# A decoder layer on eight cores: first projection in four pairs of transfers, later weights in pieces, extra dense products, early preparations

## The diff under test

The transposed input and the first weight (`kv1`) come in four pairs of transfers, and TensorE multiplies each pair's two slices as it lands, for both halves of the tokens, among the sums of squares, which are added in twos on DVE first. The first half of `k` 0 goes ahead of `rcol`, its weight ahead of the constants, and `k` 1 ahead of `gcol` and `gb`. The later weights come in pieces of 512 to 524 KB, at most four of them under way. Eight jobs (`FILLED`) begin with a 512-column product that nobody reads, written to their bank ahead of their waits. The selection matrices, zeros and casts of the routing are made in `own` and `v1` 1; `outg` is multiplied into Z early, and the square and sum after `og` are one instruction.

```diff
-    jobs = [("ssq",), ("kv1", 0), ("rcol",), ("kv1", 1), ("k", 0), ("gcol",), ("gb", 0), ("gb", 1), ("k", 1), ("kx", 0), ("kvv", 0),
+    jobs = [("ssq",), ("kv1", 0), ("kv1", 1), ("rcol",), ("k", 0), ("k", 1), ("gcol",), ("gb", 0), ("gb", 1), ("kx", 0), ("kvv", 0),
...
+FILLED = ("w5", "p5", "w6", "p6", "r1", "x", "r0", "og")
+AHEAD = 4
+for name, n in (("own", 8), ("gq", 4), ("w1_0", 4), ("w1_1", 4), ("wout", 8), ("wq_1", 8), ("wq_0", 8)):
+    PIECES[name] = (at, n)
+    at += n
...
-            half = DC + DC // 2 * S
-            sp.dma_start(XG[:, 0:half], dram["xt"][:, 0:half]).then_inc(xt_in[0], 16)
-            sp.dma_start(XG[:, half:], dram["xt"][:, half:]).then_inc(xt_in[1], 16)
-            sp.dma_start(flat(KVW[1]), dram["kv1"]).then_inc(kv_in[1], 16)
+            for i in range(4):
+                lo, hi = (DC + i * PAIR * S if i else 0), DC + (i + 1) * PAIR * S
+                sp.dma_start(XG[:, lo:hi], dram["xt"][:, lo:hi]).then_inc(xt_in[i], 16)
+                cols = slice(i * PAIR * KV1W, (i + 1) * PAIR * KV1W)
+                sp.dma_start(flat(KVW[1])[:, cols], dram["kv1"][:, cols]).then_inc(kv1_in[i], 16)
+            sp.dma_start(flat(GK[0]), dram["gk"][0]).then_inc(gk_in[0], 16)
...
-            sp.dma_start(OWNWT.rearrange("p c j n -> p (c j n)"), dram["own"]).then_inc(load_in["own"], 16)
-            sp.dma_start(flat(GQW), dram["gq"]).then_inc(load_in["gq"], 16)
+            def pieces(name, dst, src):
+                first, n = PIECES[name]
+                width = src.shape[-1] // n
+                for i in range(n):
+                    k = first + i
+                    if k >= AHEAD:
+                        sp.wait_ge(piece_in[k % AHEAD], 16 * (k // AHEAD))
+                    cols = slice(i * width, (i + 1) * width)
+                    sp.dma_start(dst[:, cols], src[:, cols]).then_inc(piece_in[k % AHEAD], 16)
+            pieces("own", OWNWT.rearrange("p c j n -> p (c j n)"), dram["own"])
+            pieces("gq", flat(GQW), dram["gq"])
...
+            def kv1_pair(b, t, i):
+                pe.wait_ge(s["ht_ready"], PAIR * (i + 1))
+                pe.wait_ge(kv1_in[i], 16)
+                for c in range(PAIR * i, PAIR * (i + 1)):
+                    last = mm(b[:, 0:KV1W], HT[:, c, t * P:(t + 1) * P], KVW[1][:, c], start=c == 0, stop=c == DC - 1)
+                return last
+            def fill(b):
+                mm(b, ONES, C[:, 0:512], start=True, stop=True)
...
                 b = begin(*job)
+                if kind in FILLED:
+                    fill(b)
                 if kind == "ssq":
                     pe.wait_ge(s["ones_ready"], 1)
                     warm(b, 13)
-                    for c in range(DC):
-                        pe.wait_ge(s["xsq_ready"], 1 + c // (DC // 2))
-                        last = mm(b[:, 0:S], ONES, SQX[:, c], start=c == 0, stop=c == DC - 1)
-                    end(last)
+                    for i in range(3):
+                        for t in range(NT):
+                            kv1_pair(bank("kv1", t), t, i)
+                        for n in ((), (0,), (1, 2))[i]:
+                            pe.wait_ge(s["xsum_ready"], n + 1)
+                            mm(b[:, 0:S], ONES, SQX[:, PAIR * n], start=n == 0, stop=False)
+                    pe.wait_ge(s["xsum_ready"], 4)
+                    end(mm(b[:, 0:S], ONES, SQX[:, PAIR * 3], start=False, stop=True))
+                elif kind == "kv1":
+                    end(kv1_pair(b, T, 3))
                 elif kind == "rcol":
+                    k_half(bank("k", 0), 0, 0)
                     pe.wait_ge(s["rstd_ready"], 1)
...
-                    link(v.tensor_tensor(OG2, OG, OG, ALU.mult))
-                    link(v.tensor_reduce(gr, OG2, AX.X, ALU.add))
+                    link(v.scalar_tensor_tensor(OG2, OG, 1.0, OG, ALU.mult, ALU.mult, accum_out=gr))
                     v.tensor_scalar(gr, gr, 1.0 / GD, EPS, ALU.mult, ALU.add).then_inc(s["og_mean"], 1)
                     dve.wait_ge(s["og_rstd"], 1)
-                    link(v.scalar_tensor_tensor(OG, OG, gr, param("outg"), ALU.mult, ALU.mult))
-                    dve.wait_ge(s["z_ready"], 1)
-                    v.tensor_tensor(OG, OG, Z, ALU.mult).then_inc(s["oc_gdn"], 1)
+                    v.scalar_tensor_tensor(OG, OG, gr, Z, ALU.mult, ALU.mult).then_inc(s["oc_gdn"], 1)
...
+                    v.tensor_tensor(Z, Z, param("outg"), ALU.mult)
```

More of the change, by code:

```diff
@@ L177 @@
 JOB = {j: n for n, j in enumerate(JOBS)}
-TAKEN = [JOBS[0], JOBS[2], JOBS[1], *JOBS[3:]]
+TAKEN = [JOBS[0], JOBS[3], JOBS[1], JOBS[2], *JOBS[4:]]
+PAIR = DC // 4
 HALF = P // 2
+FILLED = ("w5", "p5", "w6", "p6", "r1", "x", "r0", "og")
 A0, B0 = 0, DC * 2 * GW
@@ L189 @@
 RING = W_COLS // D
+AHEAD = 4
+PIECES, at = {}, 0
+for name, n in (("own", 8), ("gq", 4), ("w1_0", 4), ("w1_1", 4), ("wout", 8), ("wq_1", 8), ("wq_0", 8)):
+    PIECES[name] = (at, n)
+    at += n
 CHUNK = 8
@@ L227, in build @@
         MHALF, EPSC = sb("MHALF", 1), sb("EPSC", 1)
+        SELB, IOTA = sb("SELB", OWN, BF16), sb("IOTA", TOPK, BF16)
+        ZE, ZG = (sb(n, HH * 3 * TOPK).rearrange("p (f n) -> p f n", f=HH) for n in ("ZE", "ZG"))
         PS = ctx.enter_context(nc.psum_tensor("PS", [P, BANKS, 512], F32))
@@ L248, in build @@
         SQX = take(DC * S).rearrange("p (c t) -> p c t", c=DC)
+        HT_AT = top[0]
         HT = take(DC * S).rearrange("p (c t) -> p c t", c=DC)
@@ L324, in build @@
         HB = take(D // 2).bitcast(BF16)
-        SELB = take(OWN // 2).bitcast(BF16)
-        SELX = take(PAIRS * P // 2).bitcast(BF16).rearrange("p (n m) -> p n m", n=PAIRS)
-        QRY = take(512)
         QRYT = take(512).rearrange("p (b n) -> p b n", b=4)
@@ L332, in build @@
         KIF = take(2 * TOPK).bitcast(BF16).rearrange("p (h f k) -> p h f k", h=HH, f=2)
-        CAND = take(HH * TOPK * TOPK).rearrange("p (h a b) -> p h a b", h=HH, a=TOPK)
         RES = take(HH * TOPK).rearrange("p (h k) -> p h k", h=HH)
@@ L336, in build @@
         POSU = take(2 * HH * TOPK).bitcast(U32).rearrange("p (f n) -> p f n", f=2)
-        EQ = take(HH * TOPK * TOPK).bitcast(BF16).rearrange("p (f n a) -> p f n a", f=2, a=TOPK)
-        IOTA = take(TOPK // 2).bitcast(BF16)
         IDX = take(2 * HH * TOPK).rearrange("p (f n) -> p f n", f=2)
-        ZE, ZG = (take(HH * 3 * TOPK).rearrange("p (f n) -> p f n", f=HH) for _ in range(2))
         EROW = take(OWN).bitcast(U32)
@@ L345, in build @@
         DOTS, GELU = take(OWN), take(OWN)
+        assert top[0] <= HT_AT
+        top[0] = HT_AT
+        SELX = take(PAIRS * P // 2).bitcast(BF16).rearrange("p (n m) -> p n m", n=PAIRS)
         COEFZ = take(OWN * OWN).rearrange("p (t n) -> p t n", t=OWN)
+        CAND = take(HH * TOPK * TOPK).rearrange("p (h a b) -> p h a b", h=HH, a=TOPK)
+        EQ = take(HH * TOPK * TOPK).bitcast(BF16).rearrange("p (f n a) -> p f n a", f=2, a=TOPK)
+        QRY = take(512)
         JUNK = [take(D) for _ in range(2)]
@@ L349, in build @@
         YOUT = take(YW)
-        loads = "first params consts local own gq x fg subk wout".split()
+        loads = "first params consts local x fg subk".split()
         load_in = {n: sem(f"{n}_in") for n in loads}
-        xt_in, kv_in, w1_in, wq_in = ([sem(f"{n}_in{i}") for i in range(2)] for n in ("xt", "kv", "w1", "wq"))
-        gk_in = [sem(f"gk_in{i}") for i in range(4)]
+        piece_in = [sem(f"piece_in{i}") for i in range(AHEAD)]
+        gk_in, xt_in, kv1_in = ([sem(f"{n}_in{i}") for i in range(4)] for n in ("gk", "xt", "kv1"))
+        kv0_in = sem("kv0_in")
         ps_full = sem("ps_full")
@@ L360, in build @@
         dve_link, pool_link, act_link = sem("dve_link"), sem("pool_link"), sem("act_link")
-        names = ("ones_ready xsq_ready ht_ready rstd_ready kcv_ready vscale_ready xf_ready idx_ready gates_ready z_zero selx_ready split_low qp_zero softplus_in softplus_out exp_misc beta_ready g_ready "
+        names = ("ones_ready xsq_ready xsum_ready ht_ready rstd_ready kcv_ready vscale_ready xf_ready idx_ready gates_ready z_zero selx_ready split_low qp_zero softplus_in softplus_out exp_misc beta_ready g_ready "
                  "egs_ready bg_ready eg_ready darg_ready dexp_ready conv_ready silu_ready norms_ready l2_ready "
@@ L383, in evacuated, with landed @@
             eng.wait_ge(ps_free[n % BANKS], n // BANKS + 1)
+        def landed(eng, name):
+            until = sum(PIECES[name])
+            for r in range(AHEAD):
+                n = (until - r + AHEAD - 1) // AHEAD
+                if n > 0:
+                    eng.wait_ge(piece_in[r], 16 * n)
         def bank(*job):
@@ L400, in _ @@
         def _(sp):
-            half = DC + DC // 2 * S
-            sp.dma_start(XG[:, 0:half], dram["xt"][:, 0:half]).then_inc(xt_in[0], 16)
-            sp.dma_start(XG[:, half:], dram["xt"][:, half:]).then_inc(xt_in[1], 16)
             def flat(a):
                 return a.rearrange("p c n -> p (c n)")
```

(79 more changed lines are left out.)

## The computation

```python
h = _rmsnorm(x, attn_norm[l])
proj = h @ w_in[l]                     # 256 tokens x 1024, float32
...
o_a = _nsa(q_a, kc, vc, ks_, vs_, kw, vw, gate_a, ...)    # sparse attention
o_b = _gdn(qkv_b, z_b, a_b, b_b, ...)  # gated DeltaNet: conv, silu, triangular solve, rmsnorm(o, gain) * silu(z)
x = x + jnp.concatenate([o_a, o_b], axis=-1) @ w_out[l]
x = x + _peer(_rmsnorm(x, ffn_norm[l]), ...)

def _peer(h, w_query, subkeys, u_tab, v_tab):
    qry = (hf @ w_query).reshape(T, PEER_HEADS, 2, PEER_DKEY // 2)
    v1, i1 = lax.top_k(s1, PEER_TOPK)      # s1, s2: queries against 128 subkeys each
    v2, i2 = lax.top_k(s2, PEER_TOPK)
    ...
    top_s, top_pos = lax.top_k(cand, PEER_TOPK)
    act = jax.nn.gelu(jnp.einsum('td,thkd->thk', xb, u_tab[eb]))
    out = jnp.einsum('thk,thkd->td', gate * act, v_tab[eb])
```

## Where the time went without the edit

| | before |
|---|---|
| time, median of 3 runs | 268.84 us (267.52 to 269.95) |
| span of the profiled execution, slowest core | 266.7 us |
| spans of the eight cores | 259.1 to 266.7 us |
| PE, DVE, ACT, POOL busy | 187.6, 128.1, 43.1, 76.9 us |
| moved by DMA | 67.51 MB, of which gathers 33.56 MB |
| chain that ended last, by engine | PE 40%, POOL 13%, issue 12%, DVE 11%, another core or unknown queue 10%, DMA 10% |

### One profiled run, no edit

One profiled execution on the slowest core, in us unless ns is written; L12 is line 12 of the kernel. 1 busy time (PEld: TensorE's weight loads), 2 busy tenths in 40 slices (PEclk: granted clock), 3 DMA queues, 4 the chain that ended last, 5 costly groups with the idle time before them and its releaser, 6 DMA issues.

```text
span 266.7 us, 4607 instructions; the slowest of 8 cores (259.1 to 266.7 us)
## 1 busy us (share of the span) xinstructions
PE 187.6 (70%) x1857; PEld 120.1 (45%) x1857; DVE 128.1 (48%) x409; ACT 43.1 (16%) x100; POOL 76.9 (29%) x93
## 2 busy tenths in 40 slices
PE   8899999996966994899897100000598649965863
PEld 8689989873734682798464100000111001222520
DVE  1403867965590745623218783100499679900000
ACT  3435152230010076310012100200000000000000
POOL 3000002210100022000007077775177747745000
PEclk9999999999895997555699855555555555579979
DMA  7999999978594089980000169999999999999971
GB/s 191 333 349 343 328 354 323 334 251 315 167 305 167 2 267 318 332 349 2 0 2 9 25 197 274 324 336 345 317 336 318 332 338 314 340 323 329 315 271 51
DMA packets 13124, 67.51 MB, mean 253 GB/s; under 512 B 1584, under 2 KB 2608, under 8 KB 11440
## 3 DMA queue, kind: packets, MB, share of 16 engines
q0 software_dynamic: 9216, 33.56, 38.4%
q1 hardware_dynamic: 3888, 33.67, 38.0%
HBM read 66.90 MB, written 0.13 MB: 251 GB/s over the span
## 4 chain that ended last, share of the span: by engine, by line
PE 40%; POOL 13%; issue 12%; DVE 11%; another core or an unknown queue 10%; DMA 10%; ACT 3%; POOLq 0%; SPq 0%; DVEq 0%
POOL W L543 13%; PE PS L615 8%; PE PS L607 8%; DMA W<-in_v,E 7%; PE PS L599 3%; DMA E<-in_xt 2%; PE PS L836 2%; PE PS L621 2%; DVE E L1119 2%; PE PS L564 2%; DVE E L1084 1%; PE PS L854 1%; PE PS L628 1%; PE PS L820 1%
## 5 line engine op out<-in xcount | busy, mean ns | idle before, releaser
L890 PE MATMUL PS<-E 96*128 96x512 bf16 x64 | 32.5, 621 | 27.3 <-DVE E L1475 19.0
L1513 DVE SCALAR_TENSOR_TENSOR E<-W,PS 128x1024 f32<-128x1024 f32 x32 | 37.0, 1215 | 5.6 <-issue 4.3
L543 POOL DMA_INDIRECT W<-in_u,E x32 | 30.2, 945 | 22.5 <-issue 8.9
L543 POOL DMA_INDIRECT W<-in_v,E x32 | 30.0, 936 | 15.5 <-issue 12.4
L899 PE MATMUL PS<-W,E 128*32 128x256 f32 x256 | 23.4, 451 | 10.2 <-issue 5.1
L890 PEld LDWEIGHTS PS<-E 96*128 96x128 bf16 x64 | 4.6, 113 | 54.4 <-issue 42.5
L460 POOL TENSOR_TENSOR E<-E,MHALF 128x1 f32<-128x1 f32 (+4 forms) x8 | 6.6, 826 | 56.6 <-DVE E L1343 22.1
L615 PE MATMUL PS<-W,E 128*128 128x256 f32 (+1 forms) x96 | 22.1, 385 | 0.0
L607 PE MATMUL PS<-E,W 128*128 128x256 f32 x96 | 21.2, 379 | 0.0
L899 PEld LDWEIGHTS PS<-W,E 128*32 128x32 f32 x256 | 10.3, 124 | 23.7 <-issue 23.0
L615 PEld LDWEIGHTS PS<-W,E 128*128 128x128 f32 x96 | 17.9, 190 | 2.8 <-DMA W<-in_kv 0.3
(11 more groups left out here) (261 smaller groups left out, 280.1 us busy)
## 6 DMA issues: line engine op xcount, KB each, us to landing
W<-in_wq SPq DMA_DIRECT2D x2, 4096.0 KB, 22.6
W<-in_own SPq DMA_DIRECT2D x1, 4192.0 KB, 39.2
W<-in_gk SPq DMA_DIRECT2D x4, 1024.0 KB, 16.9
W<-in_w SPq DMA_DIRECT2D x2, 2048.0 KB, 16.3
W<-in_wout SPq DMA_DIRECT2D x1, 4096.0 KB, 18.0
W<-in_kv SPq DMA_DIRECT2D x1, 2048.0 KB, 23.8
W<-in_gq SPq DMA_DIRECT2D x1, 2048.0 KB, 44.6
W<-in_kv SPq DMA_DIRECT2D x1, 1056.0 KB, 8.6
```

The lines of the kernel that those rows point to most:

```text
L543: g.indirect_dma_start(ring(n), None, dram["u" if n < OWN else "v"], bass.IndirectOffsetOnAxis(EROW[:, t:t + 1], 0)).then_inc(row_in[n % R ...
L890: last = mm(PS[:, k + i, :], SELX[0:PARTS * OWN, n % PAIRS], HB[0:PARTS * OWN, i * 512:(i + 1) * 512], start=True, stop=True)
L1513: v.scalar_tensor_tensor(JUNK[t % 2], ring(t), 1.0, PS[:, k:k + 2, :].rearrange("p k n -> p (k n)"), ALU.mult, ALU.mult, accum_out=DOTS[:, ...
```

## A guess before measuring

The prediction took the gathers to bound the kernel's end, so only time ahead of the first counted: head 2.5 + pieces 3.5 + clock 3 + routing 1 = 10 us saved, giving 258.8 us, range 252.5 to 265.

## Timing with the edit

Change in run time: +2.9%.

The change made the kernel slower by 2.9%: a ratio of 1.0292 to the kernel before, 95% interval 1.0224 to 1.036 (median 276.42 us, 274.34 to 278.42, against 268.88, 267.52 to 269.95).

The account below looks back on a forecast made before the run.

Parts of the forecast that it names:

- What bounds the end: Kernel's end: gathers, from 152.76 to 263.29 us, keep transfer engines full for 110.5 us; only time ahead of the first counts.
- The head, 2.5 us to be gained: Kernel start: `k` 0 can start some 5 us earlier, but the silu for `kk` moves little; 2.5 us counted.
- the queue on VectorE: Head: convolution of `k` 1 now stands ahead of the decay work on DVE, so only 2.5 us is counted.
- The pieces, 3.5 us: Later weights in pieces, four under way: shorter TensorE stop in `w32`, clock drop after it gone; up to 5, 3.5 counted.
- The stop of 5.02 us: Inside `w32`: TensorE stops 5.02 us with nothing to wait for, while a 4 MB weight streams.
- instructions that come late: Inside `w32`: TensorE's stop read as instructions coming late behind the 4 MB weight transfer.
- The clock, 3 us: From 98 us on: unread products should keep TensorE's clock up; after their cost and bared waits, 3 us saved as likeliest.
- clock regained: Behind 107 us: 20 us would take half; six fills of about 0.85 us and bared waits return most; 3 us saved.
- clock not regained: Behind 107 us: clock stays at 0.50, six fills cost 1.7 us each; 272 us; slower by over 1%: 0.06.
- its 272 us: Whole kernel, adverse case: clock stays at 0.50, late instructions stay, head's gain is eaten; time 272 us.
- Routing, 1 us: Routing loses its preparations and POOL's copies beside them: 1 us saved, an estimate.

## Looking back

### Why the prediction was wrong

The change made the kernel 2.9% slower (276.4 us against 268.9), and 258.8 us had been forecast. The main cause is the new order of work in the head, in which TensorE waits 2.2 us for a silu; the second is the eight products that nobody reads. With the old head alone put back, the ratio to before went from 1.029 to 1.005; with the unread products alone taken out, to 1.012; with both, to 0.997 (0.991 to 1.003), so the rest of the change is worth nothing that can be measured. Alone in the kernel before, the unread products cost nothing that could be seen (270.0 us against 269.8); behind the new head they cost 1.7 points.

**What bounds the end: right.** The gathers were said to set it, starting from the first one and taking 110.5 us. From the first gather to the end the cores took 113.9 us on average before and 112.7 after. The loss is all in when the first gather starts: at 161.9 us on the last core, in place of 152.8.

**The head, 2.5 us to be gained: wrong, by sign, and the step that failed first.** Two things were expected: that `k` 0 could start 5 us earlier, and that the silu which `kk` waits for would move little from its end at 39.95 us. `k` 0 started 1.7 us earlier on average. On the slowest core the weight of the second pair landed at 9.9 us and that of the last at 12.6, where the whole weight had landed at 11.9 on that core before.

And the silu that `kk` waits for ended 3.4 us later on average (44.7 against 41.3), at 43.7 on the slowest core. It was not the silu that the prediction had followed. `kk` needs two silus, those of `k` 0 and of `k` 1. In the new order the convolution of `k` 1 runs on VectorE ahead of the decay work, and the silu of `k` 1, which had been the last before, ended 3.5 us earlier on average (37.8 against 41.3). But the program of ScalarE issues the silu of `k` 0 behind the decay's exponentials:

```python
                elif kind == "gb":
...
                    A(DL[:, T], DL[:, T], ACT.Exp).then_inc(s["dexp_ready"], 1)
                    if T == 1:
                        silu(0)
```

Before, that was harmless, since the silu of `k` 1 came later still. Now the decay work waits for the convolution of `k` 1, and the silu of `k` 0 with it. These are rows of VectorE (the convolutions of `k` 0 and of `k` 1) and of ScalarE on the slowest core of the changed kernel:

```profile
28.56 2.71 DVE L1142 SCALAR_TENSOR_TENSOR E<-E,PR 128x256 f32<-128x256 f32 x6
33.44 2.71 DVE L1142 SCALAR_TENSOR_TENSOR E<-E,PR 128x256 f32<-128x256 f32 x6
...
36.19 0.63 ACT L974 ACTIVATE E<-E 128x512 f32<-128x512 f32 x1 [8.58 <-DVE E L1142]
36.83 1.28 ACT L1006 ACT_TABLE_LOAD   x1
38.13 0.22 ACT L1006 ACTIVATE E<-E 128x16 f32<-128x16 f32 x1
...
41.78 1.28 ACT L974 ACT_TABLE_LOAD   x1
43.08 0.63 ACT L974 ACTIVATE E<-E 128x512 f32<-128x512 f32 x1
```

The convolution of `k` 0 is done at 31.27 us, and its silu runs at 43.08; ScalarE was idle for 8.58 us ahead of 36.19. So the late silu lacked no input, only its turn. No kernel here issued it earlier with the rest of the new order kept, so what that would give back is open.

There are also two loads of a table in 7 us here, where the kernel before had one (1.28 us at 34.83 on core 0, both silus behind it). The Trainium skill ("ScalarE: Activation LUTs", section "Table sets: the hidden batching unit") asks to batch activations by table set, as each change of set is a load; the trace agrees on that. The Trainium skill gives about 2.7 us for one there; here a load took 1.28 us and the next activation started 0.02 us behind its end, and the measurement decides.

So TensorE waited 2.2 us for the silu on all eight cores, where it had never waited. The price of a wait is more than its length: on five cores the granted clock went to 0.50 behind it, and `kk` to `own`, 18.6 us of work before, took 19.9 us on these and 19.0 on the other three. Taking `gb` ahead of `k` 1 again, alone, only moved the wait to `gcol` (1.9 us), because the first half of `k` 0 stands ahead of `rcol` and the norm's statistics came there at 21.5 us on average in place of 15.5. Taking `rcol` ahead, without the other, left the wait of 2.24 us. With both orders back, the four pairs of transfers kept and the unread products left out, there was no wait and the ratio was 0.996 (0.991 to 1.001), against 1.012 with the new orders. The prediction had seen the queue on VectorE and called it a smaller gain. It had not followed each of the two silus through ScalarE's own order, nor the statistics of the norm, which the gates and the decay need, and had counted the earlier start of one product as if the others kept their distance.

**The pieces, 3.5 us: wrong.** The stop of 5.02 us was that of one core; the longest on each of the others was 2.2 to 3.1 us. Over eight cores TensorE's idle time between `own` and `h1` was 3.6 us before and 3.9 after, and 4.9 in the changed kernel with the weights whole again. The length on one core had been taken for the usual one. Whether the stops are instructions that come late was only argued; no run tested it.

**The clock, 3 us: wrong as a sum, and the reason why the slowest core lost most.** The unread products did not keep the clock up: it fell on every core between 102.8 and 111.6 us, in or right behind a wait of 1.9 to 2.9 us that they did not cover. What they did was to bring it back sooner, but not on all. Before, it had come back between 124.9 and 130.7 us, after 27 to 31 us at 0.50; now it came back between 116.5 and 118.6 us on five of eight cores (7 to 14 us at 0.50), at 128.5 on one, at 135.4 and 141.2 on the last two. The stretch from the first score product to the first output product took 26.2 to 28.7 us, 34.2, and twice 36.9 us. Without the products it took 27.7 to 28.1 us on all 48 cores of the six kernels that lack them; with them, over 34 on 8 cores of the 40 of the five kernels that have them. The gain on the good cores was small: from `h1` to the first gather they took 62.0 us, against 62.8 on average without the products, and the other three took 68.4, 71.1 and 72.7. The two branches that the prediction set side by side (clock regained, clock not regained) both came, on different cores of one execution. The one with the loss was given a chance of 0.06 or less, and its 272 us fell short too, as it took the head for neutral at worst. With eight cores and the slowest counted, an outcome that one core in five meets is likely to be met by the kernel: the profiled execution of each of the five kernels with the products had such a core. At 0.50 an unread product took 1.7 to 2.0 us on the chain (1.7 had been reckoned), and most of that was not hidden: TensorE's idle time between the first score product and the first output product fell only from 5.5 us on average to 3.2.

**Routing, 1 us: right in direction, and not measured alone.** Without the unread products the way from the first output product to the first gather took 24.2 us, 1.6 less than the 25.8 before; the shorter output norm lies in the same stretch. In `h1` to `s`, half of that was lost again: 10.6 us against 9.8, with a stop of TensorE of up to 0.9 us for which the profile shows no cause. It is there in every kernel with the early preparations, and absent where the unread products alone were added.

### What to carry to other kernels

Moving a product earlier on the busiest engine gains only if what the other engines make out of it moves with it: follow the chain from the last input (here the norm's statistics, gates, decay, silu) through every engine's own order, table loads too, to the next product that waits, before counting the head start. An instruction whose place in one engine's program was harmless (here the silu of `k` 0 behind the decay) can become the last one once another engine's order changes. A wait that a reordering opens on TensorE may be charged a second time as a stretch at half clock. And filler work that pays on most cores is judged by the core on which it fails, since the slowest one sets the time.

### What the runs showed of the hardware that had not been expected

A fully busy TensorE did not always get its clock back. The windows of core 2 of the changed kernel:

```profile
104.00:110.00 6.00, 3.11 (x10) 1.16 (x9) 4.60 (x19) 1.60 (x8) 0.54 (x1) 0.75 1.01 317
110.00:120.00 10.00, 10.00 (x51) 7.23 (x49) 2.40 (x10) 3.11 (x10) 0.00 (x0) 0.50 0.99 311
120.00:131.00 11.00, 11.00 (x42) 9.26 (x43) 2.82 (x14) 0.55 (x2) 0.00 (x0) 0.50 0.14 58
131.00:138.00 7.00, 6.54 (x34) 3.63 (x36) 1.28 (x6) 0.56 (x2) 0.10 (x1) 0.50 0.00 0
```

It was busy for 27.5 of 28 us behind 110 and stayed at 0.50 (1.2 GHz) throughout; core 0, with the same work, was at 1.00 from 120 on. The Trainium skill ("TensorE: Matmul & The Clock Gate", section "What's actually happening") says that the gate follows how busy the engine has been, and that the full clock comes after sustained work. The fall behind a wait agrees with it (0.85 us busy of 3.00, then 0.50); these 28 us do not, if busy means what the profile counts as busy. What sets a core that regains its clock apart from one that doesn't was not found.
